# Zeros in the staging buffers, new step times and a new table of ranks in a two-layer mixer on eight cores

## The chip, the cores and the metric

One Trainium2 chip, all 8 of its cores. Each core computes one sample of the batch of 8 with the same program; the cores exchange nothing. The metric is device time in microseconds of the slowest core. A core has five engines with instruction streams of their own: TensorE (PE), VectorE (DVE), ScalarE (ACT), GpSimd (POOL) and SyncE (SP). Engines wait for each other on semaphores, and each runs its stream strictly in order.

## The reference, cut to what matters

```python
for l in range(DEPTH):                       # DEPTH = 2
    sh1, sc1, gt1, sh2, sc2, gt2 = split(silu(c) @ w_ada[l] + b_ada[l], 6)
    h  = rms_norm(x, g_pre_mix[l]) * (1 + sc1) + sh1          # x (2048, 1024) a sample
    hc = rms_norm(ctx, g_pre_mix[l]) * (1 + sc1c) + sh1c      # ctx (256, 1024)
    q, k, v, cv, cgt, sb, scg, su = split(h @ w_in[l])
    a  = window_attention(rope(q), rope(k), v, kc, vc, sink)  # band of 128, all ctx keys, a sink
    cf = silu(layer_norm(dwconv(cv * sigmoid(cgt), w_conf_dw) + b_conf_dw))   # 31 taps
    s  = sb * dwconv(scg * su, w_sc_dw)                       # 3 taps
    y  = concat(rms_norm(a), rms_norm(cf), rms_norm(s)) @ w_out[l]
    x  = x + gt1 * rms_norm(y, g_post_mix[l])
    h  = rms_norm(x, g_pre_ffn[l]) * (1 + sc2) + sh2
    u  = dwconv(h @ w_up[l], w_dw)                            # 3 taps, 2 x 2816 channels
    x  = x + gt2 * rms_norm((silu(gate(u)) * val(u)) @ w_down[l], g_post_ffn[l])
    # in layer 0 the same for ctx
```

The change touches the convolution of 31 taps: its input `u = cv * sigmoid(cgt)` needs 15 zeros ahead of the first and 15 behind the last position, of x and of ctx.

## The kernel before, in words

Tokens lie in 18 tiles of 128 (16 of x, 2 of ctx) and in five groups: groups 0 to 3 are four tiles of x each, group 4 is ctx. A layer runs in stages. *Premix*: a tile is loaded into one of three buffers (XT), squared on ACT (`sq`), its root taken on POOL (`rstd`), scaled on DVE (`xn`), transposed on PE and given its modulation on ACT or DVE (`ht`, `hd`). *Projection*: eight blocks of w_in pass through two buffers, over groups 4, 0, 1 in the first half and 2, 3 in the second. *Mixer*: attention (`score`, `exp`, `pv`, `za`), the conformer branch (`conv`, then a layer norm of `hb`, `mean`, `mu`, `cen`, `csq`, `var`, `nrm`, `sw`, `aff`, `zc`), the short convolution, and an output stage (`wo`, `psq`, `prs`, `post`, `res`) that ends in the norm ahead of the ConvFFN. *ConvFFN*: in two halves of the tokens, each first up (`up`, `tap0` to `tap2`, `silu`, `gt`) and then down (`down` and the same post steps).

The order of all this is not written by hand. `stage_order` runs a planner. Each piece of work is a chain (a generator) that names the engine it needs next and the events it waits for; `weave` repeatedly takes the chain whose next step could start first, where a chain's rank is added to that time: a higher rank makes it yield. `step` books a duration on the engine in the planner's clock and notes when its event is done. The list that comes out is emitted engine by engine, so a planned duration or a rank changes nothing but the order of instructions on each engine; waits on the chip are real semaphores. `RANK` is the table of ranks; `act(n)`, `dve(n)` and constants are the durations. `done[...]` also holds a few derived events, copied from others.

DMAs go out on two queues: SP issues the small constants, the tiles of x and ctx, all stores and the loads of `u`; POOL issues the weights, which the DMA also converts to bf16. At the start SP issues the conditioning vector, waits for the constants that POOL writes, stores zeros from a buffer ZERO into three margins of `u` for two channel halves of two layers (12 DMAs of 128 rows, 30 to 62 bytes a row), and only then goes through the planned list: vec, sink, tiles. POOL at the start issues four blocks of w_ada (16 KB a partition in memory), two blocks of w_in and the rope table.

`u` takes a way through memory. `uc` (DVE) multiplies the value in PSUM by the gate into one of four staging buffers US of 512 columns; `u_out` (SP) stores it to its columns of `d_u`; `u_in` (SP) loads windows with 28 extra columns back in another layout for `conv`. `u_in` waited for the twelve stores of zeros. `pads` (POOL) is a step that sets zeros in the buffer PP of the short convolution once a layer.

Of the kernel before, what the change touches and what calls it, by code (L numbers as in the profile page):

```python
# [24 lines left out]
UW = 540  # L25
PW = 2308
# [120 lines left out]
def act(n):  # L147
    return 0.07 + n / 1200


def dve(n):
    return 0.08 + n / 960
# [35 lines left out]
def stage_order():  # L188
# [6 lines left out]
    tiles = [0]  # L195
# [10 lines left out]
    done = {("ccb",): 6.0, ("ident",): 3.0, ("perm",): 6.0, ("zeros",): 8.0}  # L206
# [4 lines left out]
    def step(kind, *spent, **p):  # L211
# [4 lines left out]
        for engine, us, event, *landing in spent:  # L216
# [15 lines left out]
            done[event] = t  # L232

# [110 lines left out]
    def load(i, x0, key):  # L344
# [6 lines left out]
        done[("have",) + key] = done[("x_ld%d" % (u % 3), u)]  # L351
# [30 lines left out]
    def ht(gid, k, f, o, group, which):  # L382
# [3 lines left out]
        step(name, (engine, 0.15 + act(len(group) * 128), (name, gid, k)), gid=gid, k=k, f=f, o=o, tiles=group, which=which)  # L386
# [24 lines left out]
    def proj(l, half):  # L411
# [30 lines left out]
        def rope(it):  # L442
# [15 lines left out]
            step("roped", ("POOL", N / 400, ("roped", l, it["c"], g)), t1=t1, t2=t2, **it)  # L458
# [13 lines left out]
        def gate(kind, it, t1, key1, out):  # L472
            yield "ACT", [("pj", it["n"]), hold(*key1)]
            step("sig" if kind == "conf" else "su", ("ACT", act(it["N"]), ("gate", it["n"])), t1=t1, t1_free=take(*key1, *out), **it)
            if kind == "conf" and half == 1 and it["bi"] == 1 and it["g"] == 3:
                done[("gated", l)] = done[("gate", it["n"])]

        def value(kind, it, t1, gn, idx, out):
# [11 lines left out]
            done[("u",) + key] = done[("u_st%d" % us,) + key]  # L490

        for bi, (kind, idx, ch0) in enumerate(BLOCKS):
# [33 lines left out]
            done[("pj_done", l, half, bi)] = now["PE"] + LAG["PE"]  # L526
        done[("proj", l, half)] = now["PE"]

    def gnorm(l, T, ch0, nch, bank, tm):
        N = tgeom(T)[1]  # L530
        sq = []
        for ci in range(nch):
# [16 lines left out]
            step("gsq", ("DVE", dve(N), ("gsq", l, T, ch)), l=l, T=T, ch=ch, tb=tb, tb_free=tb_free)  # L549
# [22 lines left out]
    def u_loads(l, nT):  # L572
        yield "SP", [("zeros",)]
# [6 lines left out]
    def conf(l, nT):  # L580
        yield "PE", [("roped", l, c, g) for c in range(5) for g in (0, 1)]
        for T in range(nT):
            N = tgeom(T)[1]
            for cc in range(2):
# [5 lines left out]
                step("cvb", ("ACT", act(N), ("cvb", l, T, cc)), l=l, T=T, cc=cc, t_free=t_free)  # L590
            spawn(conf_norm(l, T), RANK["conf norm"])

    def conf_norm(l, T):
        N = tgeom(T)[1]
        hb = [turns("tb", 3), turns("tb", 3)]
        for cc in range(2):
# [3 lines left out]
            step("hb", ("DVE", 1.1, ("hb", l, T, cc)), l=l, T=T, cc=cc, hb=hb[cc], hb_free=hb_free[cc])  # L600
# [4 lines left out]
        for cc in range(2):  # L605
            yield "DVE", [("mu", l, T)]
            step("cen", ("DVE", 1.3, ("cen", l, T, cc)), l=l, T=T, cc=cc)
        for cc in range(2):
            yield "ACT", [("cen", l, T, cc)]
            step("csq", ("ACT", act(N), ("csq", l, T, cc)), l=l, T=T, cc=cc, hb=hb[cc])  # L610
# [3 lines left out]
        step("cln", ("ACT", act(N), ("ln", l, T, "ln")), l=l, T=T)  # L614
        yield "ACT", [("ln", l, T, "ln")]
        step("crs", ("ACT", act(N), ("rs", l, T)), l=l, T=T)
        for cc in range(2):
            yield "DVE", [("rs", l, T)]
            step("nrm", ("DVE", 1.3, ("nrm", l, T, cc)), l=l, T=T, cc=cc)
        for cc in range(2):  # L620
            for s in range(3):
                yield "ACT", [("sw", l, T, cc, s - 1) if s else ("nrm", l, T, 1), ("zc", l, T, 4) if cc else None]
                step("sw", ("ACT", act(N) + 0.08, ("sw", l, T, cc, s)), l=l, T=T, cc=cc, s=s)
            yield "DVE", [("nrm", l, T, cc), ("sw", l, T, cc, 0)]
            step("aff", ("DVE", 0.5, ("aff", l, T, cc)), l=l, T=T, cc=cc)
# [43 lines left out]
    def values(l, T, c, packs, held):  # L669
# [7 lines left out]
        step("lden", ("ACT", act(N), ("lden", l, T, c)), l=l, T=T, c=c, nk=len(packs), a_free=take("atmp", 0, "za", l, T, c))  # L677
# [1228 lines left out]
```

## Time and profile before

| | us |
|---|---|
| runs of the kernel before | 1945.51, 1945.25, 2044.77 |
| median | 1945.51 |
| profiled execution, its own time | 1964.82 |
| its span (core 6, the slowest) | 1963.2 |
| spans of cores 0 to 5 and 7 | 1941.1, 1942.6, 1940.8, 1939.5, 1943.4, 1939.2, 1961.9 |
| mean granted TensorE clock, core 6 and core 2 | 0.941, 0.957 |

The profile is of core 6. Its span is 1.6 us shorter than the execution's time. Busy time over its span: PE 1723.7 us (88%), DVE 1099.1 (56%), ACT 974.8 (50%), POOL 621.2 (32%). An engine's share is an average over stages that differ much, so the rows below go by stage. Times in rows are microseconds from the start of the span unless marked ns. A name such as `BIG<-wada` is output and input by the program's names, without buffer numbers; BIG is the large buffer that most tiles are carved from. Lines such as L1230, L1378, L1386 or L1060 are helpers through which many steps go. SPq is SP's DMA issue; `<-` in brackets names what ended the idle time before an instruction.

### The profile page before, as it was taken

Reading aid. Unit: us, or ns where it says so; the run is one execution under the profiler, and the core shown is the slowest. Engines: PE = TensorE matmul, PEld = TensorE weight load, DVE = VectorE, ACT = ScalarE, POOL = GpSimd, SP = SyncE. Lnnn points to the kernel's source line nnn. Section 1 sums busy time; section 2 is a strip of 40 time slices with the busy share of each in tenths; the row PEclk is TensorE's granted clock in tenths of the full one; section 3 lists DMA queues with packets and bytes.
Section 4 is the critical chain, followed back from the end, with each engine's and each line's share of the span. In section 5 each row is a group of like instructions: output and inputs, shape, how many; then the busy total and the mean of one; then the engine's idle time right before and its main releaser. Section 6 shows DMA issues by size and latency. Waiting matters only on the chain.

```text
span 1963.2 us, 34504 instructions; the slowest of 8 cores (1939.2 to 1963.2 us)
## 1 busy us (share of the span) xinstructions
PE 1723.7 (88%) x11190; PEld 893.7 (46%) x11308; DVE 1099.1 (56%) x2108; ACT 974.8 (50%) x1767; POOL 621.2 (32%) x611
## 2 busy tenths in 40 slices
PE   0599987878679999999999889988868999999997
PEld 0354443443345554455554444443324555445543
DVE  0434352665578882299852223756637988138841
ACT  0532366676566552355543422788845555125531
POOL 1113131423144433343323212323224443334423
PEclk9888897989689999999999999999989999999999
DMA  9467878847238643254322445441225664335412
GB/s 143 148 132 115 147 133 151 175 113 151 51 84 179 112 76 108 75 108 66 65 52 91 114 100 98 98 110 66 75 86 133 117 112 71 108 110 101 86 50 85
DMA packets 65935, 205.87 MB, mean 105 GB/s; under 512 B 9184, under 2 KB 21088, under 8 KB 64224
## 3 DMA queue, kind: packets, MB, share of 16 engines
q0 software_dynamic: 27648, 106.06, 32.9%
q1 hardware_dynamic: 38112, 97.60, 15.6%
q8 instruction: 96, 1.57, 0.3%
q14 instruction: 79, 0.65, 0.1%
HBM read 271.70 MB, written 37.98 MB: 158 GB/s over the span
## 4 chain that ended last, share of the span: by engine, by line
PE 64%; DVE 10%; ACT 10%; issue 9%; DMA 5%; POOL 1%; another core or an unknown queue 1%; SPq 0%; DVEq 0%; ACTq 0%; POOLq 0%
PE psf L1060 62%; DVE BIG L1386 7%; ACT BIG L1230 5%; DMA ESC<-sink 2%; ACT TMP L1230 2%; ACT HT L1230 1%; PE psf L1082 1%; ACT XN L1230 1%; DMA gates<-GCT 1%; DMA BIG<-wada 1%; DVE BIG L1579 1%; DVE TMP L1378 0%; DVE BIG L1378 0%; POOL STAT L1596 0%
## 5 line engine op out<-in xcount | busy, mean ns | idle before, releaser
L1060 PE MATMUL psf<-HT,BIG 128*128 128x386 bf16 (+5 forms) x4934 | 916.7, 347 | 24.9 <-DVE BIG L1386 6.9
L1060 PE MATMUL psf<-BIG 128*128 128x512 bf16 (+8 forms) x3546 | 634.2, 372 | 81.8 <-ACT BIG L1230 41.1
L1060 PEld LDWEIGHTS psf<-HT,BIG 128*128 128x128 bf16 x4960 | 488.4, 99 | 437.9 <-issue 101.1
L1386 DVE SCALAR_TENSOR_TENSOR BIG<-psf,VEC,BIG 128x384 f32<-128x384 f32 (+4 forms) x968 | 581.0, 626 | 69.8 <-ACT BIG L1230 33.7
L1060 PEld LDWEIGHTS psf<-BIG 128*128 128x128 bf16 (+3 forms) x3608 | 265.8, 101 | 423.7 <-issue 178.9
L1230 ACT ACTIVATE BIG<-psf,VEC 128x384 f32<-128x384 f32 (+2 forms) x484 | 283.6, 587 | 277.4 <-PE psf L1060 273.6
L1230 ACT ACTIVATE TMP<-psf 128x512 f32<-128x512 f32 (+1 forms) x156 | 92.2, 592 | 377.4 <-PE psf L1060 377.2
L1683 POOL TENSOR_TENSOR BIG<-BIG 128x1152 bf16<-128x1152 bf16 (+1 forms) x88 | 197.2, 2242 | 173.0 <-DVE BIG L1386 163.6
L1596 POOL TENSOR_TENSOR STAT<-STAT,NHALF 128x1 f32<-128x1 f32 x138 | 86.8, 630 | 522.0 <-DVE STAT L1383 521.3
L1230 ACT ACTIVATE BIG<-psf 128x512 bf16<-128x512 f32 (+2 forms) x362 | 198.0, 587 | 90.3 <-PE psf L1060 88.4
L1659 POOL TENSOR_TENSOR XT<-XT,TMP 128x512 f32<-128x512 f32 x136 | 173.9, 1298 | 69.4 <-DVE TMP L1386 68.2
L1378 DVE TENSOR_TENSOR STAT<-STAT 128x1 f32<-128x1 f32 x68 | 13.6, 200 | 260.8 <-ACT TMP L1230 260.5
L1082 PE MATMUL psf<-IDENT,XN 128*128 128x128 bf16 x560 | 57.6, 247 | 79.3 <-DVE XN L1382 53.4
L1670 POOL DMA_DIRECT2D BIG<-wup x88 | 50.7, 576 | 240.2 <-PE psf L1060 236.3
L1230 ACT ACTIVATE BIG<-BIG 128x1152 bf16<-128x1152 bf16 (+3 forms) x124 | 119.9, 967 | 9.5 <-DVE BIG L1386 7.6
L1386 DVE SCALAR_TENSOR_TENSOR TMP<-psf,STAT,GB 128x512 f32<-128x512 f32 x136 | 95.8, 746 | 47.5 <-POOL STAT L1596 40.1
L1082 PEld LDWEIGHTS psf<-IDENT,XN 128*128 128x128 bf16 x560 | 41.6, 110 | 96.9 <-issue 93.3
L1230 ACT ACTIVATE XN<-XT 128x1024 bf16<-128x1024 f32 x70 | 73.7, 1058 | 15.8 <-DMA XT<-x 6.3
L1230 ACT ACTIVATE HT<-psf,AB 128x512 bf16<-128x512 bf16 (+1 forms) x96 | 68.2, 744 | 20.9 <-PE psf L1082 19.5
L1386 DVE SCALAR_TENSOR_TENSOR BIG<-BIG,VEC,TMP 128x512 bf16<-128x512 bf16 (+1 forms) x72 | 59.1, 860 | 32.2 <-ACT TMP L1230 32.2
L1060 PE MATMUL psf<-BIG,ONESB 128*64 128x512 bf16 (+3 forms) x496 | 74.9, 327 | 0.0
L1635 POOL DMA_DIRECT2D BIG<-win x32 | 17.6, 552 | 166.6 <-PE psf L1060 162.3
(77 smaller groups left out, 958.3 us busy)
## 6 DMA issues: line engine op xcount, KB each, us to landing
BIG<-wup POOLq DMA_DIRECT2D x88, 512.0 KB, 6.1
xs_scratch<-XT SPq DMA_DIRECT2D x52, 512.0 KB, 2.6
XT<-xs_scratch SPq DMA_DIRECT2D x51, 512.0 KB, 3.7
BIG<-wada POOLq DMA_DIRECT2D x40, 512.0 KB, 7.4
BIG<-win POOLq DMA_DIRECT2D x32, 512.0 KB, 6.5
XT<-x SPq DMA_DIRECT2D x32, 512.0 KB, 5.2
BIG<-wdn POOLq DMA_DIRECT2D x22, 512.0 KB, 6.2
BIG<-u SPq DMA_DIRECT2D x32, 270.0 KB, 7.6
```

The costliest lines, as they stand in the source:

```text
L1060: return pe.matmul(out, lhsT, rhs, start=start, stop=stop, skip_group_check=True)
L1082: i = pe.transpose(psb[f][:, o + t * 128:o + (t + 1) * 128], XN[:, t, k * 128:(k + 1) * 128], IDENT[:])
L1230: return act.activation(out=out, in_=in_, func=func, **kw)
L1378: return dve.tensor_tensor(out=out, in0=in0, in1=in1, op=op)
L1386: return dve.scalar_tensor_tensor(out=out, in0=in0, scalar=s, in1=in1, op0=op0, op1=op1)
L1579: dve.tensor_copy(CROW[ur][:, c + e:c + n], t[:, e:n])
L1596: return pool.tensor_tensor(out=out, in0=in_, in1=NHALF[:, 0:1], op=ALU.pow)
L1635: pool.dma_start(out=WIN[buf][:, :, :], in_=wv).then_inc(*landed("win%d" % buf, l, half, bi))
L1659: pool.tensor_tensor(out=x, in0=x, in1=TMP[t1][:, :], op=ALU.add).then_inc(*mark("res", u, hf))
L1670: pool.dma_start(out=WUP[p % 3][:, :, :], in_=wuv).then_inc(*landed("wup%d" % (p % 3), l, half, p))
L1683: pool.tensor_tensor(out=GT[:, p, 0:width], in0=CROW[ub][:, 0:width], in1=CROW[ub + 1][:, 0:width], op=ALU.mult).then_inc(*mark("gt", l, h ...
```

## The change: zeros, step times, ranks

The twelve stores of zeros, the buffer ZERO and `u_in`'s wait for them go away. The staging buffers US get 560 columns; `pads`, once a layer, sets columns 0 to 14 and 527 to 557 of each of the four to zero; `uc` writes its product so that it ends at column 526; `u_out` stores zeros along with the product where a margin is next to it (group 0: 527 columns, group 3: 543, ctx: 272, else 512) and waits for `pads`. In the planner, step durations are replaced (so many that the core stands here), events that were copied by value follow the event that they stand for (`same`), `u_out` waits for `pads` in the plan too, and the table of ranks is new.

```diff
-def act(n):
-    return 0.07 + n / 1200
-def dve(n):
-    return 0.08 + n / 960
+def act(n, more=0.0):
+    return 0.05 + more + n / 1200
+def dve(n, more=0.0):
+    return 0.068 + more + n / 960
...
-RANK = {"ht": 0.0, "rope": 0.0, "conf norm": 0.16, "values": 0.08, "exps": 0.08, "residual": -0.06, "norm": 0.0,
-        "finish": -0.14, "tail ht": -0.12, "transposes": 0.0, "scores": 0.0, "conf": 0.0, "short": 0.0, "tail": -0.01,
-        "late": -0.35, "next": 0.0, "up": 0.64, "gated": 0.09}
+RANK = {"ht": 0.0, "rope": -0.28, "conf norm": 0.13, "values": 0.04, "exps": 0.07,
+        "residual": 1.05, "norm": 0.045, "finish": -0.17, "tail ht": -0.07, "transposes": -0.1, "scores": -0.05,
+        "conf": -0.02, "short": 0.23, "tail": -0.02, "late": -0.41, "next": 0.045, "up": 0.48, "gated": -0.35}
...
+    def same(event, other):
+        done[event] = done[other]
...
-            yield "SP", [out]
+            yield "SP", [out, ("zeros", l)]
...
-            step("hb", ("DVE", 1.1, ("hb", l, T, cc)), l=l, T=T, cc=cc, hb=hb[cc], hb_free=hb_free[cc])
+            step("hb", ("DVE", 0.068 + N / 1920, ("hb", l, T, cc)), l=l, T=T, cc=cc, hb=hb[cc], hb_free=hb_free[cc])
...
-            step("cen", ("DVE", 1.3, ("cen", l, T, cc)), l=l, T=T, cc=cc)
+            step("cen", ("DVE", dve(N), ("cen", l, T, cc)), l=l, T=T, cc=cc)
...
-            step("nrm", ("DVE", 1.3, ("nrm", l, T, cc)), l=l, T=T, cc=cc)
+            step("nrm", ("DVE", dve(N), ("nrm", l, T, cc)), l=l, T=T, cc=cc)
...
-        step("res", ("POOL", 1.35, ("res", u, hf)), u=u, hf=hf, t1=t1)
+        step("res", ("POOL", 1.23, ("res", u, hf)), u=u, hf=hf, t1=t1)
...
-        step("gt", ("POOL", 0.3 + width / 580, ("gt", l, half, p)), l=l, half=half, p=p, ub=ub, width=width, ns=ns)
+        step("gt", ("POOL", 0.05 + width / 508, ("gt", l, half, p)), l=l, half=half, p=p, ub=ub, width=width, ns=ns)
...
-                tt(US[us][:, 0:N], psf[f][:, 0:N], TW[t1][:, 0:N], ALU.mult).then_inc(*mark("uc", l, idx, g))
+                tt(US[us][:, 527 - N:527], psf[f][:, 0:N], TW[t1][:, 0:N], ALU.mult).then_inc(*mark("uc", l, idx, g))
...
             def pads(l):
+                for u_ in US:
+                    pool.memset(u_[:, 0:15], 0.0)
+                    pool.memset(u_[:, 527:558], 0.0)
...
             def u_out(l, idx, g, N, us):
-                off = 2094 if g == 4 else 15 + 512 * g
+                a, b = {0: (0, 527), 3: (15, 558), 4: (271, 543)}.get(g, (15, 527))
+                off = 1823 if g == 4 else 512 * g
+                w.wait_ge(*after("zeros", l))
                 w.wait_ge(*after("uc", l, idx, g))
-                sp.dma_start(out=d_u[l][128 * idx:128 * idx + 128, off:off + N], in_=US[us][:, 0:N]).then_inc(*landed("u_st%d" % us, l, idx, g))
+                sp.dma_start(out=d_u[l][128 * idx:128 * idx + 128, off + a:off + b], in_=US[us][:, a:b]).then_inc(*landed("u_st%d" % us, l, idx, g))
...
-                w.wait_ge(*after("margins", 11))
...
-            w.wait_ge(*after("const"))
-            n = 0
-            for u_ in d_u:
-                for cc in range(2):
-                    for a, b in ((0, 15), (2063, 2094), (2350, 2366)):
-                        sp.dma_start(out=u_[128 * cc:128 * cc + 128, a:b], in_=ZERO[:, 0:b - a]).then_inc(*landed("margins", n))
-                        n += 1
```

## Rows read from the trace of the kernel before

**Rows 1.** The page's busy tenths of PE in 40 equal slices of the span.

```profile
PE   0599987878679999999999889988868999999997
```

**Rows 2.** Busy time by stretch, core 6: stretch, engines (instructions), granted clock, DMA share, GB/s.

```profile
0.00:72.30 72.30, 9.32 (x176) 8.60 (x177) 10.45 (x26) 13.41 (x23) 9.48 (x29) 1.00 0.84 157
240.00:606.00 366.00, 291.87 (x2581) 150.09 (x2609) 214.86 (x435) 241.97 (x468) 117.83 (x128) 0.86 0.58 124
606.00:1110.00 504.00, 491.56 (x2743) 267.01 (x2760) 319.71 (x658) 236.62 (x408) 184.97 (x156) 0.99 0.41 89
1230.00:1512.00 282.00, 229.18 (x1786) 109.33 (x1810) 170.86 (x306) 203.53 (x396) 85.75 (x82) 0.93 0.33 90
```

**Rows 3.** Timeline, 0 to 75 us: start, us, engine, operation, count, idle before.

```profile
2.17 7.53 SPq L1754 DMA_DIRECT2D u<-ZERO  x12
...
51.10 1.28 ACT L1230 ACT_TABLE_LOAD   x1 [46.69 <-DMA ESC<-sink]
...
58.78 2.74 PE L1060 MATMUL psf<-CCB,BIG 128*128 128x2 bf16 x96
...
67.58 0.19 DVE L1378 TENSOR_TENSOR MODC<-psf,VEC 128x32 f32<-128x32 f32 x1
...
72.37 2.85 PE L1060 MATMUL psf<-HT,BIG 128*128 128x256 bf16 x19
```

**Rows 4.** DMA queues from 10 to 46 us: packets, MB, share of 16 engines.

```profile
q0 software_dynamic: 930, 5.78, 100.9%
q1 hardware_dynamic: 914, 0.03, 3.4%
```

**Rows 5.** Loads of wada, then of rope, 0 to 60 us: issue and landing.

```profile
L1616 POOL DMA_DIRECT2D BIG<-wada x4: 547/562/577, 4.0 to 5.5; - x4
...
DMA to landing us min/median/max: 12.0/20.8/29.8
...
L1625 POOL DMA_DIRECT2D BIG<-rope x1: 607/607/607, 7.1 to 7.1; - x1
...
DMA to landing us min/median/max: 41.4/41.4/41.4
```

**Rows 6.** SP's DMA queue from 47 to 54 us.

```profile
q1 hardware_dynamic: 732, 1.70, 74.6%
```

**Rows 7.** The chain that ended last, then PE's timeline: tile x7 and group 1.

```profile
76.78 4.21 DMA XT<-x
...
89.79 1.01 PE L1060 MATMUL psf<-HT,BIG 128*128 128x512 bf16 x2 [1.36 <-DVE HT L1383]
```

**Rows 8.** DVE operations on TMP, whole span: ns min/median/max, first and last start.

```profile
L1378 DVE TENSOR_TENSOR TMP<-TMP x36: 414/683/1937, 241.6 to 1391.5; 128x512 f32<-128x512 f32 x32, 128x256 f32<-128x256 f32 x4
...
L1378 DVE TENSOR_TENSOR BIG<-psf,TMP x20: 423/692/697, 77.1 to 1152.3; 128x512 bf16<-128x512 f32 x16, 128x256 bf16<-128x256 f32 x4
L1460 DVE CAST TMPB<-TMP x18: 286/420/1494, 223.7 to 1368.4; 128x512 bf16<-128x512 f32 x16, 128x256 bf16<-128x256 f32 x2
```

**Rows 9.** A memset of pads, whole span; SP's timeline at layer 1's first store.

```profile
L1628 POOL MEMSET BIG<- x2: 126/166/205, 7.6 to 1112.0; 128x2 bf16 x2
...
1114.09 9.75 SPq L1699 DMA_DIRECT2D u<-BIG  x4
```

**Rows 10.** PE's waits, 240 to 606 and 1230 to 1512 us: total, times, longest.

```profile
PE psf L1060 <- ACT BIG L1230: 20.1, 29, 4.4
...
PE psf L1060 <- DVE BIG L1378: 5.9, 5, 2.6
...
PE psf L1060 <- ACT BIG L1230: 23.0, 26, 4.8
...
PE psf L1060 <- DVE BIG L1378: 2.7, 1, 2.7
PE psf L1060 <- DVE TMPB L1378: 2.6, 1, 2.6
```

**Rows 11.** POOL's residual adds, from the page's costliest groups.

```profile
L1659 POOL TENSOR_TENSOR XT<-XT,TMP 128x512 f32<-128x512 f32 x136 | 173.9, 1298 | 69.4 <-DVE TMP L1386 68.2
```

More of the change, by code:

```diff
@@ L205, in stage_order @@
     now = {e: 0.0 for e in LAG}
-    done = {("ccb",): 6.0, ("ident",): 3.0, ("perm",): 6.0, ("zeros",): 8.0}
+    done = {("ccb",): 6.0, ("ident",): 3.0, ("perm",): 6.0}
     chains = []
@@ L350, in load @@
         step("x_in", ("SP", 0.1, ("x_ld%d" % (u % 3), u), 1.8), u=u, s=u % 3, i=i, x0=x0, x_free=x_free, stored=stored.get(i))
-        done[("have",) + key] = done[("x_ld%d" % (u % 3), u)]
+        same(("have",) + key, ("x_ld%d" % (u % 3), u))
     def loads(items, x0, key):
@@ L359, in norm @@
         xn_free = take("xn", t, "tr", gid, 7)
-        step("sq", ("ACT", 1.1, ("sq", u)), u=u, t=t, src=src, xn_free=xn_free)
+        step("sq", ("ACT", 1.14, ("sq", u)), u=u, t=t, src=src, xn_free=xn_free)
         yield "DVE", [("sq", u)]
-        step("ms", ("DVE", 0.16, ("ms", u)), u=u, t=t)
+        step("ms", ("DVE", 0.11, ("ms", u)), u=u, t=t)
         yield "POOL", [("ms", u)]
-        step("rstd", ("POOL", 0.5, ("rstd", u)), u=u, t=t)
+        step("rstd", ("POOL", 0.53, ("rstd", u)), u=u, t=t)
         yield "DVE", [("rstd", u)]
-        step("xn", ("DVE", 0.75, ("xn", u)), u=u, t=t)
+        step("xn", ("DVE", 0.67, ("xn", u)), u=u, t=t)
     def transposes(gid, group, us, which, banks, rank=0.0):
@@ L385, in ht @@
         yield engine, [("tr", gid, bank_end(gid, k)), ("ab", gid[0], which)]
-        step(name, (engine, 0.15 + act(len(group) * 128), (name, gid, k)), gid=gid, k=k, f=f, o=o, tiles=group, which=which)
+        step(name, (engine, act(len(group) * 128, 0.2) if engine == "ACT" else 0.03 + len(group) * 128 / 1200, (name, gid, k)), gid=gid, k=k, f=f, o=o, tiles=group, which=which)
     def premix(l, groups, banks):
@@ L457, in rope @@
             yield "POOL", [("rotm", n, 1)]
-            step("roped", ("POOL", N / 400, ("roped", l, it["c"], g)), t1=t1, t2=t2, **it)
+            step("roped", ("POOL", N / 417, ("roped", l, it["c"], g)), t1=t1, t2=t2, **it)
         def ctx_copy(it):
@@ L475, in gate @@
             if kind == "conf" and half == 1 and it["bi"] == 1 and it["g"] == 3:
-                done[("gated", l)] = done[("gate", it["n"])]
+                same(("gated", l), ("gate", it["n"]))
         def value(kind, it, t1, gn, idx, out):
@@ L525, in proj @@
             ends[("pj_done", l, half, bi)] = ("pj", jobs[0] - 1)
-            done[("pj_done", l, half, bi)] = now["PE"] + LAG["PE"]
-        done[("proj", l, half)] = now["PE"]
+            same(("pj_done", l, half, bi), ("pj", jobs[0] - 1))
+        same(("proj", l, half), ("pj", jobs[0] - 1))
     def gnorm(l, T, ch0, nch, bank, tm):
@@ L548, in gnorm @@
                 tb, tb_free = tbs[1], tb_frees[1]
-            step("gsq", ("DVE", dve(N), ("gsq", l, T, ch)), l=l, T=T, ch=ch, tb=tb, tb_free=tb_free)
+            step("gsq", ("DVE", 0.068 + N / 1920, ("gsq", l, T, ch)), l=l, T=T, ch=ch, tb=tb, tb_free=tb_free)
             sq.append(tb)
@@ L842, in rope_load @@
         step("rope_ld", ("POOL", 0.6, ("rope", l), 6.4), l=l)
-        step("pads", ("POOL", 0.6, ("zeros", l)), l=l)
+        step("pads", ("POOL", 1.2, ("zeros", l)), l=l)
     def program():
@@ L865, in program @@
             if l + 1 == DEPTH:
-                done[("ada", l)] = now["PE"]
+                same(("ada", l), ("proj", l, 1))
                 spawn(wup_loads(l))
@@ L893, in wup_after @@
         yield "POOL", [("ada_mm", l + 1, 23)]
-        done[("ada", l)] = at[0]
+        same(("ada", l), ("ada_mm", l + 1, 23))
         yield from wup_loads(l)
```

46 lines of the change are left out of this document (22 added, 24 removed).

## The prediction

> **What bounds the kernel now.** I read four views, from the outside in. The busy digits by slice [rows 1] show TensorE (PE) at 9 and above nearly everywhere but in three places: the first two slices (some 98 us, digits 0 and 5), a band in the middle of each layer, and the very end. The table by stage [rows 2] puts numbers on it for the profiled core 6. From 606 to 1110 us (the ConvFFN of layer 0) PE is busy 491.6 of 504 us: nothing that other engines do can win much there. From 0 to 72.3 us it is busy 9.3 us, so 63 us are lost. The mixer stages, 240 to 606 and 1230 to 1512 us, lose 366.0 - 291.9 = 74 us and 282.0 - 229.2 = 53 us. The change touches the first loss directly (no margin stores) and the other two through the order of the work (the new table and step times).
>
> The third view is the timeline of the start [rows 3]. SP issues the conditioning vector and from 2.17 us on twelve stores of zeros (7.53 us of issue); vec, sink and the tiles of x stand behind them in SP's order. ScalarE (ACT) stands still for 46.69 us until sink lands, since the exponential of sink is the first thing in its order after the conditioning vector, and all squares of the first norms stand behind that. The fourth view, the DMA queues, says why 4 KB take so long. Between 10 and 46 us [rows 4] the two DMA queues move almost the same number of packets, 930 and 914, at 100.9% of the 16 engines for POOL's queue and 3.4% for SP's. The engines take one packet from each in turn. A packet of zeros is tiny, but each waits for a packet of a weight load. The twelve stores have 12 x 128 rows, 96 on each of 16 engines, while POOL's queue holds 4 blocks of wada, 2 of win and rope: 7 loads x 128 rows / 16 = 56 turns. So SP's real loads come through only when POOL's queue runs dry. Rope landed at 7.1 + 41.4 = 48.5 us [rows 5], and ACT goes on at 51.1 [rows 3].
>
> **The change part by part.**
>
> *The start.* Twelve DMAs and their 1536 rows leave SP's queue, and so does SP's wait for the constants. Vec, sink, two ctx tiles and x0 are then issued from 2.2 us on, and most of them pass before POOL's first weights move. What is late next is the modulation: the first projection needs all four wada blocks. They landed from 4.0 + 12.0 = 16.0 us to 5.5 + 29.8 = 35.3 us [rows 5]. Three blocks of 8 turns took 19.3 us, 0.80 us a turn, beside zeros that cost almost nothing. After the change the packets that take turns with them are tiles of x, 512 KB each in 8 turns. SP's queue alone moved 1.70 MB in 74.6% of 7 us [rows 6], so a tile costs the engines 0.52 / 1.70 x 5.2 = 1.6 us. During the 32 turns of wada at most four tiles can slip in, so the last block lands between 35.3 us (none) and 35.3 + 6.4 = 41.7 us. I take three tiles, 40.1 us, because a slot of the three input buffers comes free only when its norm is done. One block of modulation matmuls (0.9 us, a third of the 2.7 us that three take) and the step from the modulation column at 67.58 to the first projection at 72.37 [rows 3], 4.8 us, make it 45.8 us instead of 72.4.
>
> That isn't yet the gain: PE then runs block 0 for ctx and group 0 in 5.4 us and stops for group 1, whose matmuls began at 89.79 us [rows 7]. Tile x7 was issued at 76.78 and landed 4.2 us later, and group 1 began 13.0 us after the issue [rows 7], so 8.8 us pass from landing to matmul. After wada POOL's queue needs 48.5 - 35.3 = 13.2 us for win and rope [rows 5], and tiles x4 to x7 are served in the same turns, up to 4 x 1.6 = 6.4 us more. If x4 begins before 40.1, as the slots allow, some 3 us of that are saved: x7 lands at 40.1 + 13.2 + 3 = 56.3 us and group 1 begins at about 65 us. Bounds: 35.3 + 13.2 + 1.6 + 8.8 = 58.9 us if the tiles keep ahead, 40.1 + 13.2 + 6.4 + 8.8 = 68.5 us if all four come last. So 24.8 us are gained, between 21 and 31. From 89.8 on PE was nearly full, and the loads after it are released by PE's own progress, so this stays.
>
> *Wider staging stores and the zeros in the buffers.* The stores carry up to 543 instead of 512 columns in the same 18 DMAs and rows. The product on VectorE (DVE) now begins 30 bytes into its buffer; its group holds products at odd offsets already (those for PP) and goes from 423 (256 columns) to 697 ns [rows 8], so this is nothing. Eight memsets more on POOL per layer, at 0.2 us or less each [rows 9]: in layer 0 they stand behind the issue of the weight loads, in layer 1 at 1112 us, just before SP's first store of that layer at 1114.09. Nothing, and at most 1.6 us in layer 1 if the store waits; behind it on SP wait loads of u that the convolution needs much later.
>
> *Step times and ranks.* These move no work, only each engine's order. In the mixers the old plan books 1.1 us for a cast and 1.3 us for four differences and products per conformer norm; the trace has medians of 0.42 and 0.68 us [rows 8]. The new plan books 0.34 and 0.60: per chain 2 x 0.77 + 4 x 0.70 = 4.3 us less, over nine chains 39 us of DVE time that never existed. Which waits can that cause? Those of PE on DVE's tensor operations: 5.9, 2.7 and 2.6 us [rows 10], together 11 us. The larger waits end on ACT's exponentials (20.1 and 23.0 us), whose time hardly changes in the plan. I take 7 us of the 11 as gain. The bounds are wide, since every rank is new: a fifth of the 127 us of idle won (25 us), or 13 us lost.
>
> The sum: 25 + 7 = 32 us less. The profiled execution took 1964.8 us with a span of 1963.2; its slowest cores ran 1% behind the others, and the median of the runs, 1945.5 us, answers to the other six. Microseconds saved at the start are the same for both, so I put the sum on the median: 1945.5 - 32 = 1913 us.
>
> **A rule weighed.** DVE steps fed from PSUM hold at 692 ns with a maximum of 697; those with all inputs in SBUF have medians of 420 and 683 ns but maxima of 1494 and 1937 [rows 8]. The Trainium skill, "SBUF — State Buffer", section "Who interferes with whom", says that such DVE steps and a GpSimd step that reads SBUF exclude each other, the later one waiting for the whole of the other. The trace agrees in kind. It speaks against the change, since a table of unhindered times books nothing for that wait; the second rival below is this, priced from rows.
>
> **The rivals.**
>
> *The new order wins more.* If PE's waits on ACT fall too, by 20 us of the 43 [rows 10], and the granted clock in the first mixer (0.86 [rows 2], a mean between its levels of 1.2 and 2.4 GHz; 0.99 where PE has no gaps) rises as they close, the mixers give 18 to 35 us: about 1890 us. For it: the new plan's start matches the chip, the old one assumed a start without the stall. Against: nothing in the table changes how much ACT has to do.
>
> *The short times are too short.* POOL is busy 118 of 366 and 86 of 282 us in the mixers [rows 2], a third. Of the 18 casts and 36 differences and products [rows 8] a third would meet an operation of POOL and wait up to 1.25 us (1937 - 683), 22 us unplanned; if half reaches PE and nothing else is won, 1945.5 - 25 + 11 = 1931 us.
>
> *The start was the weights' alone.* If POOL's queue holds up SP's whatever stands in it, vec and sink land near 46 us again, and only the issue time goes: 0 to 8 us, about 1940 us. The equal packet counts [rows 4] speak against it.
>
> *Slower than before.* The add of the residual goes from rank -0.06 to 1.05, so it yields to whatever POOL could start within 1.1 us. It takes 1.30 us [rows 11], and the norm, the transposes and the ConvFFN's first matmuls wait for it. There are 34 tiles in the two output stages. If each is held back 1.1 us and PE sees it all, 37 us come on top of -25: 1957 us. It decides from 25 / 34 = 0.74 us a tile. Against: POOL is idle two thirds of the time there, and only the last tile of each of nine groups is waited for, 10 us.
>
> **How the numbers follow.** My forecast (1900 to 1925) gets 0.55, the greater gain 0.20, the short times 0.14, the start without a gain 0.06, the slower end 0.05. The range runs from 1888 (31 + 25 us gained) to 1938 (21 gained, 13 lost); outside lie the lowest part of the greater gain, most of the two last cases and a little of the second, under 0.2. Two per cent, about what a measurement of this kernel can tell from no change, is 39 us: faster than 1906.6 us means the greater gain and the lower edge of mine, 0.32; slower than 1984 us 0.02; within 0.66.
>
> **What would show it.** Sink lands before 8 us, and ACT's wait for it is gone. SP's queue moves 4 KB packets between POOL's from 6 us on. The last wada block lands near 40 us, the first projection starts near 46, group 1 near 65. PE's idle time in the mixers falls from 127 to about 120 us, with less waiting on DVE's tensor operations and the same on ACT's. The ConvFFN stages stay as long as they are. I am wrong if wada lands much later than 42 us (tiles of x cost it more than a turn), if the sink still lands late, or if the mixers change by more than 25 us either way.

## The result and the profile after

The changed kernel takes 1876.3 us (median of four runs, 1876.0 to 1878.9) beside 1945.5 us for the kernel before on the same chip (median of 1945.25, 1945.51 and 1947.92). Its fourth run, 2044.77 us, fell in a slower state of the chip, and such runs are left out of every ratio here. The ratio is 0.9644, 95% interval 0.9625 to 0.9663: 69 us less, more than twice the 32 us that were forecast, and below the range of 1888 to 1938. The profiled execution took 1876.57 us with a span of 1875.0 (core 6).

The page's busy digits of TensorE answer to [rows 1]: the start loses less, the band in the first mixer is filled.

```profile
PE   1799978887999999999999899889889999999997
```

To see where the 69 us come from I divide each execution at the same four TensorE instructions: layer 0's first projection matmul of 512 columns (group 0 of x; ctx's, of 256 columns, begin 2 to 3 us earlier), the last up matmul of the first half of its tokens, layer 1's first projection matmul, and the last up matmul of that layer's first half. The stretch from a projection to the last up is called that layer's mixer below; it holds the projection, the mixer and the first up matmuls. Rows 2 are of core 6, whose span is some 20 us longer than that of six others, so here core 4 stands for both kernels. Columns: stretch, its length, busy time of PE, PEld, DVE, ACT and POOL (instructions), granted TensorE clock, DMA share, GB/s. Before:

```profile
0.00:74.67 74.67, 11.70 (x192) 10.52 (x193) 11.59 (x29) 15.90 (x27) 9.48 (x29) 1.00 0.82 153
74.70:713.60 638.90, 560.63 (x4362) 297.77 (x4359) 390.31 (x741) 371.22 (x681) 203.72 (x213) 0.91 0.64 129
713.60:1084.10 370.50, 359.51 (x1962) 188.92 (x1961) 202.35 (x456) 160.29 (x287) 132.00 (x115) 0.99 0.33 80
1084.10:1642.70 558.60, 502.02 (x3390) 252.64 (x3388) 346.10 (x596) 330.15 (x600) 170.79 (x162) 0.95 0.45 99
...
465.50:501.20 35.70, 19.99 (x149) 10.41 (x146) 17.95 (x38) 17.78 (x34) 1.14 (x2) 0.52 0.22 59
1426.80:1465.00 38.20, 23.42 (x110) 10.82 (x111) 15.55 (x34) 13.87 (x29) 12.04 (x13) 0.84 0.24 80
```

After:

```profile
0.00:54.30 54.30, 12.44 (x193) 10.90 (x195) 11.77 (x29) 15.63 (x26) 10.38 (x37) 1.00 0.97 190
54.30:671.70 617.40, 546.00 (x4313) 291.11 (x4358) 395.45 (x741) 368.62 (x681) 204.84 (x212) 0.94 0.67 135
671.70:1041.00 369.30, 357.66 (x1944) 189.13 (x1961) 201.96 (x456) 160.33 (x287) 131.31 (x115) 0.99 0.33 81
1041.00:1572.40 531.40, 489.73 (x3353) 249.38 (x3388) 348.42 (x596) 328.43 (x600) 173.78 (x170) 0.97 0.48 104
...
453.80:472.20 18.40, 12.36 (x84) 5.73 (x83) 10.70 (x30) 10.75 (x28) 4.05 (x5) 0.91 0.27 41
1374.70:1412.00 37.30, 33.82 (x187) 18.50 (x191) 24.58 (x48) 18.12 (x33) 12.62 (x11) 0.95 0.31 69
```

The start is 20 us shorter, the first mixer 21 to 22, the second 27; the ConvFFN stretch does not move (370.5 and 369.3). The last two lines of each fence are pieces near the ends of the mixers: in layer 0 from the last scores to the first up matmul, in layer 1 some 38 us from the first up matmul on. There PE was busy for 20.0 of 35.7 and 23.4 of 38.2 us; afterwards 33.8 of 37.3 in layer 1. In the mixers of core 4 after, 49 and 37 matmul records are missing (the counts behind PE's busy time), so that time is compared with core 6 of after, whose counts are those of core 4 before:

```profile
53.48:670.47 616.99, 554.32 (x4362) 292.55 (x4359) 395.01 (x741) 368.31 (x681) 204.25 (x213) 0.94 0.66 135
...
1039.79:1574.48 534.69, 495.72 (x3390) 249.85 (x3388) 348.31 (x596) 328.31 (x600) 173.78 (x170) 0.97 0.47 104
```

In the two mixers idle time falls from (638.9 - 560.6) + (558.6 - 502.0) = 134.9 us to 62.7 + 39.0 = 101.7 us, and busy time, for the same matmuls, by 6.3 + 6.3 = 12.6 us.

The start after, timeline of core 6 (start, us, engine, operation, count, idle before and its releaser), answers to [rows 3, 5, 7]:

```profile
1.99 0.42 SPq L1722 DMA_DIRECT2D ESC<-sink  x1
...
5.36 1.28 ACT L1233 ACT_TABLE_LOAD   x1 [0.50 <-DMA ESC<-sink]
...
42.71 0.99 PE L1063 MATMUL psf<-CCB,BIG 128*128 128x2 bf16 x32 [6.58 <-DMA BIG<-wada]
44.78 1.06 ACT L1233 ACTIVATE XN<-XT 128x1024 bf16<-128x1024 f32 x1 [5.29 <-DMA XT<-x]
46.03 0.15 DVE L1386 TENSOR_SCALAR STAT<-STAT 128x1 f32<-128x1 f32 x1 [4.74 <-ACT XN L1233]
46.14 0.19 DVE L1381 TENSOR_TENSOR MODC<-psf,VEC 128x32 f32<-128x32 f32 x1
...
50.93 1.48 PE L1063 MATMUL psf<-HT,BIG 128*128 128x256 bf16 x6
...
71.56 4.00 PE L1063 MATMUL psf<-HT,BIG 128*128 128x512 bf16 x9 [1.36 <-DVE HT L1386]
```

ACT's wait for sink, 46.69 us before, is 0.50 us. The last block of wada is used at 42.71 us, as soon as it has landed, ctx's first projection starts at 50.93 (72.37 before) and group 1 at 71.56 (89.79). The DMA queues from 10 to 46 us, after:

```profile
q0 software_dynamic: 904, 4.85, 83.1%
q1 hardware_dynamic: 617, 2.26, 18.4%
```

SP's queue now moves 2.26 MB in the time in which it moved 0.03 MB [rows 4]. The Trainium skill, "DMA: Bandwidth & Descriptors", section "Queues, rings and completion order", says that a DMA engine goes round the queues that have work for it, a packet from each. The trace agrees with 930 packets to 914 before.

### The profile page after: what moved, and what is told of

Read it like the earlier page. It is cut to its first block, busy times and chain, and to the rows that moved or that the text cites. A ratio compares the mean times of both kernels' runs of the same rounds, so it can differ in the third digit from the quotient of the medians.

```text
span 1875.0 us, 34611 instructions; the slowest of 8 cores (1861.1 to 1875.0 us)
## 1 busy us (share of the span) xinstructions
PE 1708.2 (91%) x11308; PEld 879.9 (47%) x11308; DVE 1104.1 (59%) x2108; ACT 969.9 (52%) x1767; POOL 624.6 (33%) x626
## 4 chain that ended last, share of the span: by engine, by line
PE 70%; DVE 7%; issue 7%; ACT 7%; DMA 6%; POOL 2%; DVEq 0%; SPq 0%; ACTq 0%; POOLq 0%
PE psf L1063 68%; DVE BIG L1389 4%; ACT BIG L1233 3%; DMA XT<-x 2%; ACT TMP L1233 2%; DMA BIG<-win 1%; PE psf L1085 1%; DMA BIG<-wada 1%; ACT HT L1233 1%; ACT XN L1233 1%; POOL STAT L1599 1%; DVE TMP L1389 1%; POOL XT L1664 1%; DMA XT<-xs_scratch 1%; DMA GB<-gates 1%
## 5 line engine op out<-in xcount | busy, mean ns | idle before, releaser
L1063 PE MATMUL psf<-HT,BIG 128*128 128x386 bf16 (+5 forms) x4960 | 903.4, 342 | 11.8 <-DVE BIG L1389 4.5
L1063 PE MATMUL psf<-BIG 128*128 128x512 bf16 (+9 forms) x3608 | 636.8, 369 | 51.5 <-ACT BIG L1233 31.2
L1063 PEld LDWEIGHTS psf<-HT,BIG 128*128 128x128 bf16 x4960 | 482.5, 98 | 406.4 <-issue 30.6
L1389 DVE SCALAR_TENSOR_TENSOR BIG<-psf,VEC,BIG 128x384 f32<-128x384 f32 (+4 forms) x968 | 579.8, 625 | 68.8 <-ACT BIG L1233 33.2
L1063 PEld LDWEIGHTS psf<-BIG 128*128 128x128 bf16 (+3 forms) x3608 | 261.9, 100 | 402.8 <-issue 161.1
L1381 DVE TENSOR_TENSOR STAT<-STAT 128x1 f32<-128x1 f32 x68 | 10.7, 158 | 238.9 <-ACT TMP L1233 238.6
L1389 DVE SCALAR_TENSOR_TENSOR TMP<-psf,STAT,GB 128x512 f32<-128x512 f32 x136 | 95.8, 746 | 40.5 <-POOL STAT L1599 37.1
L1386 DVE TENSOR_SCALAR STAT<-STAT 128x1 f32<-128x1 f32 x138 | 21.0, 152 | 113.6 <-ACT XN L1233 105.9
L1233 ACT ACTIVATE HT<-psf,AB 128x512 bf16<-128x512 bf16 (+1 forms) x96 | 68.5, 746 | 14.7 <-PE psf L1085 13.1
L1385 DVE TENSOR_SCALAR XN<-XT,STAT 128x1024 bf16<-128x1024 f32 x70 | 55.7, 796 | 24.1 <-POOL STAT L1599 23.3
```

Source lines behind the costliest of these rows:

```text
L1063: return pe.matmul(out, lhsT, rhs, start=start, stop=stop, skip_group_check=True)
L1233: return act.activation(out=out, in_=in_, func=func, **kw)
L1381: return dve.tensor_tensor(out=out, in0=in0, in1=in1, op=op)
L1385: return dve.tensor_scalar(out=out, in0=in0, scalar1=s1, scalar2=None, op0=op0)
L1386: return dve.tensor_scalar(out=out, in0=in0, scalar1=s1, scalar2=s2, op0=op0, op1=op1)
L1389: return dve.scalar_tensor_tensor(out=out, in0=in0, scalar=s, in1=in1, op0=op0, op1=op1)
```

## The experiments

Theory: the start and the order of work are separate gains; the order's gain is that PE meets fewer and shorter gaps at the end of each mixer, where output tiles, late convolutions and up matmuls meet. Rivals: the start's gain and the order's are one (earlier loads move the mixers), or the order's gain needs the new table and durations as a whole. The ratios are to the kernel before on the same chip; the stretches are of one profiled execution, each the median over its eight cores, in us, divided as above; the last 11.9 us, the same in every kernel, stand in no column.

| kernel | ratio | interval | start | mixer 0 | ConvFFN 0 | mixer 1 | rest |
|---|---|---|---|---|---|---|---|
| before | 1 | | 73.9 | 638.9 | 370.6 | 558.7 | 288.8 |
| after | 0.9644 | 0.9625-0.9663 | 53.2 | 614.8 | 369.3 | 532.2 | 288.7 |
| a1_after, the same again | 0.9653 | 0.9634-0.9673 | 53.4 | 619.7 | 368.5 | 530.5 | 288.7 |
| s1_zeros_only | 0.9912 | 0.9893-0.9931 | 53.5 | 645.5 | 370.6 | 558.5 | 288.8 |
| s2_order_only | 0.9722 | 0.9699-0.9745 | 74.4 | 615.4 | 367.8 | 531.1 | 288.7 |
| s3_old_ranks | 0.9723 | 0.9702-0.9745 | 54.0 | 626.0 | 369.2 | 540.1 | 289.0 |
| s4_old_steps | 0.9726 | 0.9698-0.9755 | 53.6 | 637.1 | 368.8 | 530.4 | 288.8 |
| p1_pack | 0.9747 | 0.9710-0.9784 | 54.0 | 618.7 | 369.3 | 544.7 | 288.7 |
| r1_norm | 0.9789 | 0.9757-0.9821 | 53.8 | 634.5 | 367.1 | 540.4 | 288.7 |
| r2_rope | 0.9844 | 0.9805-0.9882 | 53.7 | 633.2 | 368.9 | 559.0 | 288.6 |
| r3_conf | 0.9876 | 0.9859-0.9892 | 53.6 | 630.7 | 370.2 | 567.4 | 288.8 |
| r4_exps | 0.9775 | 0.9755-0.9794 | 53.9 | 630.7 | 367.3 | 544.5 | 288.7 |
| f1_start | 0.9622 | 0.9598-0.9645 | 57.1 | 609.3 | 368.5 | 530.8 | 288.7 |

After and its repeat differ by 5 us in mixer 0 and 2 in mixer 1: differences below that are not read from a single profile.

**Start and order apart.** s1_zeros_only is the kernel before with the zeros as changed; s2_order_only has the twelve stores back, with the new durations, events and ranks.

```diff
 s1_zeros_only, against the kernel before
+                for u_ in US:
+                    pool.memset(u_[:, 0:15], 0.0)
+                    pool.memset(u_[:, 527:558], 0.0)
-            w.wait_ge(*after("const"))
-            ... the twelve stores from ZERO
 s2_order_only: the reverse of this, against the changed kernel
```

> The zeros come from the staging buffers, the planner's step times and ranks are those of before. Theory A (two separate gains: the start, and the order in the mixers): group 1 begins near 71.6 us as in the changed kernel, the mixers keep their gaps, and the time falls by 18 to 22 us, to about 1925. Rival B (the old order suffered in the mixers because the whole start came late against the plan): the mixers improve too, and the time falls by 35 us or more.

> The stores of zeros stay as before; step times and ranks are the new ones. Theory A: about 50 us less than before, near 1896, with ACT still waiting for sink until 51 us. Rival B: 25 us less or fewer, since the new order is late against its plan as well.

Measured: 17 us (0.9912, a little under the 18 to 22 expected) and 54 us (0.9722) less than before, together 71, within the intervals the 69 of the whole. They are separate, and the order is three quarters of it. s1's start is 20 us shorter; not all of that reaches the end, since its mixer 0 is 3 to 7 us longer. One wait there grew: PE's idle time ahead of transposes, until DVE has scaled a tile of x (XN), is 5.3 us in mixer 0 before and 10.8 in s1 (medians of the eight cores), ahead of group 1. So group 1 begins at 73.51 us for 89.31 (core 4), 15.8 us earlier and not 20, which is about what the time shows.

**Durations and ranks apart.** Both from the changed kernel.

```diff
 s3_old_ranks
-RANK = {"ht": 0.0, "rope": -0.28, "conf norm": 0.13, ...
+RANK = {"ht": 0.0, "rope": 0.0, "conf norm": 0.16, ...
 s4_old_steps
-            step("cen", ("DVE", dve(N), ("cen", l, T, cc)), ...
+            step("cen", ("DVE", 1.3, ("cen", l, T, cc)), ...
 ... and all other durations and derived events as before
```

> The changed kernel with the old table of ranks: zeros and step times are new. If the truer step times carry the gain in the mixers (rival C), it stays near 1880. If the table of ranks carries it, it is near 1920. My theory is a share for each, since the step times were off by up to 0.8 us a step and the table was made for them: about 1900.

> The changed kernel with the old step times (and the derived events as before): zeros and ranks are new. If the ranks carry the gain by themselves, near 1880. If ranks and step times belong together, a table made for other times has no reason to fit: 1900 to 1930, and it may be no better than the old table. Rival C says near 1925.

Each alone wins 36 to 37 us on top of the zeros (0.9912 less 0.9723 or 0.9726), both together 52. In mixer 1 they do not add: the ranks alone reach all of it (558.5 to 530.4), the durations two thirds. In mixer 0 they nearly do: the durations alone win 19.5, the ranks 8.4, both 26 to 31. s3 came as expected (about 1900), s4 better than expected (1897, where 1900 to 1930 was forecast for a table made for other times). Two different edits of the planner that win the same microseconds in mixer 1 point to a place there.

**The place in layer 1: output tiles back to back.** TensorE's timeline of core 4 at the last mixer group's output tiles, before:

```profile
1438.91 5.27 PE L1060 MATMUL psf<-BIG 128*128 128x512 bf16 x16
1447.18 3.62 PE L1060 MATMUL psf<-BIG 128*128 128x512 bf16 x16 [3.00 <-DVE TMP L1386]
1453.80 3.61 PE L1060 MATMUL psf<-BIG 128*128 128x512 bf16 x16 [3.00 <-DVE TMP L1386]
1460.41 0.38 PE L1082 MATMUL psf<-IDENT,XN 128*128 128x128 bf16 x4 [3.00 <-DVE TMP L1386]
```

Every tile (16 matmuls of 512 columns) waits 3.00 us for the post of the one ahead of it to free the PSUM banks. After, up matmuls (128x385) stand between:

```profile
1385.13 3.61 PE L1063 MATMUL psf<-BIG 128*128 128x512 bf16 x16
1388.58 4.12 PE L1063 MATMUL psf<-HT,BIG 128*128 128x385 bf16 x24
1392.75 3.40 PE L1063 MATMUL psf<-BIG 128*128 128x512 bf16 x15
1395.99 8.08 PE L1063 MATMUL psf<-HT,BIG 128*128 128x385 bf16 x48
1404.55 3.40 PE L1063 MATMUL psf<-BIG 128*128 128x512 bf16 x15 [0.48 <-DVE TMP L1389]
```

The old table plans 0, 0 and 5 up jobs (8 matmuls each) between the four tiles, the new one 3, 6 and 6. p1_pack takes the changed kernel and puts the ConvFFN's steps behind the first three tiles again:

```diff
+def regroup(order):
+    at = {(p["t"], p["hf"]): n for n, (k, p) in enumerate(order) if k == "wo" and p["l"] == 1 and p["T"] == 3}
+    a, b = at[0, 0], at[2, 1] + 1
+    later = ("up", "tap0", "tap1", "tap2", "silu", "gt", "wup")
+    return order[:a] + [s for s in order[a:b] if s[0] not in later] + [s for s in order[a:b] if s[0] in later] + order[b:]
...
+        order = regroup(order)
```

> The changed kernel, with one thing put back by hand: in layer 1 the ConvFFN steps (up, taps, silu, gate, transposes) that its planner placed between the first and the third output tile of the last mixer group stand behind those tiles again, as in the kernel before; start, durations, ranks and the rest of the order are the changed kernel's. Theory (the layer's gain is that up matmuls fill TensorE's waits for the post of the previous output tile): in layer 1 the waits of about 3.0 us ahead of the output tiles come back, three to four of them, and the stretch from layer 1's first projection to the last up of the mixers' end rises from 531 us to 540-545 us; layer 0 stays at 617 us; the total is 8 to 14 us above the changed kernel, ratio to the kernel before .969 to .972. Rival (the gain lies in the order of the mixers ahead of the last group, or in a higher clock there): layer 1 stays at 531 us within 3 us and the ratio at .964.

Measured: mixer 1 rises from 530.5 to 532.2 us to 544.7, as expected, and mixer 0 stays. The ratio is 0.9747, some 19 us above the changed kernel, more than the 8 to 14 expected and the 12 to 14 of the stretch, though its interval is 7 us wide each way. The waits are back (core 4; the helpers' lines are 8 further down):

```profile
1388.55 0.99 PE L1071 MATMUL psf<-BIG 128*128 128x512 bf16 x2 [3.02 <-DVE TMP L1397]
...
1396.85 3.61 PE L1071 MATMUL psf<-BIG 128*128 128x512 bf16 x16 [3.00 <-DVE TMP L1397]
...
1422.01 3.36 PE L1071 MATMUL psf<-HT,BIG 128*128 128x386 bf16 x12 [3.19 <-DVE BIG L1397]
```

The theory holds for about half of the layer's 27 us. The edit moves the taps and the loads of the up weights too, and the last line shows PE waiting for DVE's results later, so 13 us is not the price of the two or three waits of 3 us alone.

**One number of the old table.** The order is fragile: small steps of a single rank flip the pattern. Each kernel is s1_zeros_only with one number changed, and the first two were chosen to differ in the pattern of layer 1 (3, 4, 3 and 0, 0, 5 up jobs).

```diff
 r1_norm
-"norm": 0.0,
+"norm": 0.045,
 r2_rope
-"rope": 0.0,
+"rope": -0.28,
```

> The kernel with the new start alone (old durations, old ranks), and one number of the old table changed: norm 0 to 0.045. Its order now has 3, 4 and 3 up jobs between the output tiles of layer 1's last group, where the old table has 0, 0 and 5. Theory (what counts is up jobs between the output tiles): layer 1's stretch to the last up of the mixers' end falls from 558.5 us to 540-548 us, the total by 10 to 20 us from the kernel with the new start alone. Rival (the new durations and ranks win by the whole of their order, one number does little): the stretch stays at 555-560 us.

> As the run with norm changed, but another number of the old table is changed, rope 0 to -0.28, the table's largest step but for short; the order keeps 0, 0 and 5 up jobs between layer 1's last output tiles. Theory (up jobs between the output tiles): layer 1's stretch stays at 558 us within 4 us. Rival (any move towards the new table wins its share, since it shortens the wait of the scores for rotated tiles): it falls by 6 us or more.

Mixer 1 falls by 18 us with the pattern (540.4) and stays without it (559.0), as expected. Not expected: both win 11 to 12 us in mixer 0 against s1's profile (645.5; before, with the same order there, has 638.9). For r2 the ratio says the same, 13 us in all with nothing won in mixer 1; r1 wins 24 in all, where 10 to 20 were expected.

The traces of all kernels but p1_pack sort by this pattern (r3 and r4 are described below). With 0, 0 and 5 up jobs between the last four output tiles (before, s1, r2, r3) mixer 1 takes 558.5 to 567.4 us, and PE waits 9.3 to 10.0 us there for the post (median of the eight cores). With 3 or 4 (s3, r1, r4) it takes 540.1 to 544.5, with waits of 0.8 to 4.4; with 3, 6 and 6 or 3, 6 and 4 (after, its repeat, s2, s4, f1) 530.4 to 532.2, with 1.0 to 1.4. Waits for ACT's exponentials in mixer 1 also set these two last sets apart (18.5 to 23.9 us and 15.3 to 18.2), so that 3 and 6 differ by the count alone is not shown.

**The place in layer 0: ctx's convolutions.** Before, they stand last in PE's order, right ahead of the first output tile of the last group (core 4; 128*32 is the convolution, 128x512 x16 the output tile):

```profile
485.00 1.90 PE L1060 MATMUL psf<-BIG 128*32 128x256 bf16 x32 [5.21 <-ACT TMP L1230]
...
494.93 6.19 PE L1060 MATMUL psf<-BIG 128*128 128x512 bf16 x16 [3.57 <-DVE BIG L1386]
```

r3_conf and r4_exps move them forward by one number; r4 has the up jobs of layer 1 between the tiles too (3, 3, 3), r3 has not (0, 0, 5).

```diff
 r3_conf
-"conf": 0.0,
+"conf": -0.02,
 r4_exps
-"exps": 0.08,
+"exps": 0.07,
```

> The kernel with the new start alone, and one number of the old table changed: conf 0 to -0.02, which places ctx's two convolutions of layer 0 ahead of the last mixer group's scores in TensorE's order, where the old table has them last, right ahead of the group's first output tile, with waits of 5.2 and 3.6 us there. In layer 1 the up jobs between the last output tiles stay 0, 0, 5. Theory (in layer 0 the gain is these late convolutions, in layer 1 the up jobs between the output tiles, each by itself): layer 0's stretch from the first projection to the last up of the mixers' end falls from 642 us to 622-632, layer 1's stays at 558 within 4 us, and the total falls by 9 to 18 us from the kernel with the new start alone, ratio .982 to .986. Rival (layer 0's gain comes from the whole of the durations and ranks): layer 0 stays within 5 us of 642.

> The kernel with the new start alone, and one number of the old table changed: exps 0.08 to 0.07. Its order has both places at once: ctx's convolutions of layer 0 stand ahead of the last group's scores, and 3, 3 and 3 up jobs stand between layer 1's last output tiles. Theory (these two places are most of the order's gain): layer 0 at 620-632 us, layer 1 at 533-545 us, the total 25 to 45 us under the kernel with the new start alone, ratio .968 to .978. Rival (durations and ranks win as a whole): both stretches within 6 us of 642 and 558 us, ratio above .987.

> The changed kernel as it is, once more, beside the two runs above and the kernel before on the same chip, so that its stretches by layer have a second profile. Every theory: layer 0 at 610-620 us, layer 1 at 528-537 us on the undisturbed cores, ratio .962 to .968.

In r3 the convolutions run earlier without such a wait, and the output tiles follow with less (core 4, from two stretches of its timeline):

```profile
432.68 4.94 PE L1061 MATMUL psf<-BIG 128*32 128x256 bf16 x52
...
457.57 5.27 PE L1061 MATMUL psf<-BIG 128*128 128x512 bf16 x18 [0.45 <-ACT HT L1231]
...
465.89 3.61 PE L1061 MATMUL psf<-BIG 128*128 128x512 bf16 x16 [1.31 <-DVE TMP L1387]
```

Mixer 0 falls to 630.7 us in both, as expected, 15 below s1's profile. But this place is shown less well than the one in layer 1. r2_rope's trace has the convolutions early too (at 416 and 422 us, first up at 491, core 4), which fits its gain. r1_norm's has them last, as in s1 (at 471.5, last scores at 461.6), with a wait of 1.2 us where s1 has 5.2, and its mixer 0 is at 634.5, only 4 us above r3 and r4: a late convolution alone need not cost the 15 us. Mixer 1 is 544.5 in r4, as expected, but 567.4 in r3, 9 us worse than expected: the three waits of 3.00 us are there, and on core 6 a new wait of 3.7 us for the weights of the output projection, and PE's busy time is 10 us longer at a lower granted clock (0.93 and 0.95 ahead of and behind the first up, 0.95 and 0.97 in s1). The changed kernel's repeat lies as expected (619.7, 530.5, 0.9653). So r3 wins 7 us in all (0.9876; 9 to 18 expected) and r4 27 us (0.9775; 25 to 45 expected), half of what the new durations and ranks win, with one number moved by a hundredth.

**A shorter start.** f1_start is the changed kernel with these moves:

```diff
-    done = {("ccb",): 6.0, ("ident",): 3.0, ("perm",): 6.0}
+    done = {("ccb",): 6.0, ("ident",): 3.0, ("perm",): 13.0}
-            spawn(ada_first_block(blk), -3.0)
+            spawn(ada_first_block(blk), 2.0)
...
-                yield "POOL", [hold("win", buf)]
+                yield "POOL", [hold("win", buf)] + ([("xn", 7)] if (l, half, bi) == (0, 0, 1) else [])
...
+        yield "POOL", [] if l else [("xn", 9)]
         step("rope_ld", ("POOL", 0.6, ("rope", l), 6.4), l=l)     # moved behind the win loads' start
```

> The changed kernel with three more moves at the start: the rope tables' load on GpSimd's queue behind the normed tile of x9, layer 0's second projection weights behind the normed tile of x7, and in the plan the conv weights of ctx and the first adaLN matmuls behind ctx's norm and transposes. Theory (what holds the start now is the x tiles behind 1.7 MB of other loads in flight, and x0's square behind ctx's transposes): x tiles land earlier, group 1's projection starts at 60-67 us instead of 71.6, and the total is 4 to 11 us under the changed kernel, ratio to the kernel before .958 to .962. Rival (the four adaLN weight blocks alone set the first projection, and what is deferred collides with them later): the first projection stays at 51 us and the ratio at .964 or above.

Missed. The first projection of x starts 4 us later (57.1), and mixer 0 is shorter by about as much or a little more; group 1 begins at 70.20 us on core 6 (71.56 in the changed kernel, 60 to 67 expected). The last block of wada lands 1.8 us later there (38.9 us after its issue for 37.1), and its matmuls run at 47.84 us for 42.71, behind the transposes of a tile of x that PE waits for first. The ratio, 0.9622, is not told apart from the changed kernel's. Pushing tiles ahead of the four blocks of wada gains little.

## Why the prediction was wrong

*The start.* Right in kind. Sink landed before 5.36 us (forecast: before 8), SP's packets went out between POOL's, PE starts 21 us earlier. As a term it was mis-sized: 24.8 us forecast with a lower bound of 21, 17 to 20 measured (s1's ratio and stretch). Two sub-steps were late. The last wada block came at 42.71, not 40.1, above the bound of 41.7: beside the tiles of x that took turns with it, it came 7.4 us later than before and not the 4.8 booked for three. And the modulation column came 3.4 us after that block's matmuls began, not 0.9: on DVE it stands behind the mean square of a tile of x that landed only at 44.8 (46.03 in the timeline). The first projection thus came at 50.93 for 45.8, and group 1 at 71.56 for 65, beyond the bound of 68.5.

*Stores and memsets at nothing.* Borne out where it can be read: in s1, which has them, mixer 1 and both ConvFFN stretches are as before to 0.2 us.

*Step times and ranks, 7 us.* This is the step that failed. Measured alone the order is worth 54 us (s2_order_only), twice the upper bound of 25. The sum priced only waits that the shortened steps themselves end, PE's on DVE's tensor operations [rows 10]. But durations and ranks decide the whole list. The same view of before held other groups for which the sum had no term: output tiles waiting for the post of the one before (DVE TMP L1386), convolutions waiting for ACT, matmuls waiting for a late operand of the mixer (DVE BIG L1386). PE's waits of core 6 in mixer 0, then in mixer 1 (total, times, longest), before:

```profile
PE psf L1060 <- ACT TMP L1230: 12.6, 9, 5.2
PE psf L1060 <- DVE BIG L1386: 9.2, 3, 4.9
PE psf L1060 <- DVE BIG L1378: 7.3, 6, 2.6
PE psf L1060 <- DVE TMP L1386: 7.2, 3, 5.8
...
PE psf L1060 <- DVE TMP L1386: 6.2, 3, 3.0
PE psf L1082 <- DVE TMP L1386: 3.3, 2, 3.0
```

After, with two groups that grew and, in mixer 1, ACT BIG, which answers to [rows 10]:

```profile
PE psf L1085 <- DVE XN L1385: 11.5, 5, 4.1
PE psf L1063 <- DVE MODC L1381: 8.7, 5, 3.0
PE psf L1063 <- DVE BIG L1389: 6.3, 7, 1.7
PE psf L1063 <- DVE BIG L1381: 4.2, 4, 1.9
...
PE psf L1063 <- ACT TMP L1233: 2.2, 3, 1.3
PE psf L1063 <- DVE TMP L1389: 1.1, 2, 0.6
...
PE psf L1063 <- ACT BIG L1233: 15.3, 19, 2.5
...
PE psf L1063 <- DVE TMP L1389: 1.4, 4, 0.6
```

The five groups that end on ACT TMP, DVE BIG L1386 and DVE TMP L1386 held 38.5 us, and what answers to them holds 11.0 now; none of them stood in the sum. The waits of the kind that it did price behaved much as booked: PE's waits for operands that DVE's tensor operations make (BIG, TMP, TMPB and XN; L1378, L1381 after) fall in both mixers of core 6 from 22.0 to 14.7 us, though the three groups of [rows 10] alone only from 12.6 to 10.0. Two groups grew: transposes waiting for a scaled tile of x (DVE XN), from 6.5 to 16.5 us over both mixers, and matmuls waiting for the modulation (DVE MODC), from 0.5 to 8.7.

The sum had no term for the clock either: of the 45.8 us that the mixers lose between the two profiles, 33.2 are idle time and 12.6 are shorter busy time of the same matmuls, at granted clocks of 0.94 and 0.97 for 0.91 and 0.95. In layer 0's stalled 35.7 us the granted clock was 0.52, near the lower of its two levels (1.2 of 2.4 GHz), and PE stood idle for almost half of it; the stretch of 18.4 us that answers to it has 0.91. That the closed gaps raised the clock is not shown by itself: in the same execution of before, core 6 had 0.88 in the first mixer, with the order of core 4, and took 23 us more.

The lower edge of the range had a slip of its own (1945.5 - 31 - 25 is 1889.5, not 1888); neither edge reaches the result.

*The rivals.* "The new order wins more" was nearest, with 1890 us, and its mechanism is seen in part: the clock rises, and PE's waits on ACT's exponentials fall, on core 6 from 20.6 and 23.0 us in the two mixers to 16.7 and 15.3, though by 12 us and not the 20 that it took. "The short times are too short" falls: durations alone win 37 us (s3_old_ranks). The stretched steps that it rests on are still there; DVE's steps on TMP after, in ns min/median/max:

```profile
L1381 DVE TENSOR_TENSOR TMP<-TMP x36: 393/684/1756, 171.0 to 1338.5; 128x512 f32<-128x512 f32 x32, 128x256 f32<-128x256 f32 x4
L1381 DVE TENSOR_TENSOR BIG<-psf,TMP x20: 427/694/697, 58.8 to 1087.2; 128x512 bf16<-128x512 f32 x16, 128x256 bf16<-128x256 f32 x4
L1463 DVE CAST TMPB<-TMP x18: 283/423/1499, 159.8 to 1308.8; 128x512 bf16<-128x512 f32 x16, 128x256 bf16<-128x256 f32 x2
```

Medians and maxima are those of [rows 8] within some 10%; only steps without a PSUM operand stretch. The Trainium skill, "SBUF — State Buffer", section "Who interferes with whom", says that a DVE instruction with two SBUF inputs contends with a GpSimd instruction that reads SBUF. The trace agrees in kind; what the stretched steps cost in time was not measured. "The start was the weights' alone" falls with sink's landing. "Slower", the residual's rank of 1.05, falls: s4_old_steps, with the new ranks and the old durations, is faster than s1 in both mixers, and the ConvFFN stretches, with the other half of the residual adds, are 368 to 369 and 289 us in every kernel with it.

*Still open.* About half of mixer 1's 27 us is the interleaved up jobs, as p1_pack, r1_norm and r4_exps show from both sides. What separates the kernels at 540 to 545 us from those at 530 was not isolated; their traces differ in the up jobs and in the waits for the exponentials. In mixer 0 another 11 to 16 us are won beyond the kernels with early convolutions (630.7 to 614.8 or 619.7), and which waits they are was not isolated either. How the gain would divide at a constant clock was not tried either.

## What to carry to other kernels

When a planner's costs change, price the whole order: list PE's longest waits at the borders between stages, whatever engine ends them, and ask what independent work could stand there. Cut both executions at the same instructions before comparing; a stage table says in which layer the time went and leaves the start out of the argument. And an order from a greedy planner is fragile: one rank moved by 0.01 was worth 27 us here, so a table's gain says little about whether its numbers are true.

## What the runs showed of the hardware

The same matmuls took 12.6 us less of PE's time in the order with fewer and shorter gaps, at granted clocks of 0.94 and 0.97 for 0.91 and 0.95. If the gaps set the clock, which no run here isolates, a gap cost more than its own length. With two queues that share the DMA engines, the last weight block arrived 7 us later (42.7 for 35.3 us) while the queues together moved only a fifth more, 7.1 MB for 5.8 MB from 10 to 46 us.
